# Sample attention: value rows and probabilities as two fp16 halves, in a ring of two

## The chip, the cores and the metric

The kernel runs on one core of a Trainium2 chip. The metric is the device time of one execution in microseconds (us), as the median of several runs. The engines are named as the profile names them: PE (TensorE), ACT (ScalarE), DVE (VectorE), POOL (GpSimd) and SP (SyncE, which only issues DMAs here).

## What is computed

The kernel is one inference step of a decoder layer for a prompt of 512 tokens and 8 sample tokens. The change touches one piece of it: the attention of the 8 samples. For each sample an indexer has picked 256 of 4097 positions. Their keys and values are gathered from a paged cache, and each of 8 heads (4 heads share one of 2 key/value heads) attends to them:

```python
k_sel = jnp.where(is_new, k[b_ix, new_ix], cache_k[layer, phys, off])
v_sel = jnp.where(is_new, v[b_ix, new_ix], cache_v[layer, phys, off])
...
logits = jnp.einsum('btngd,btknd->btngk', qg, k_sel) * A_HEAD_DIM ** -0.5
p = jax.nn.softmax(jnp.where(valid, logits, -jnp.inf), axis=-1)
o = jnp.einsum('btngk,btknd->btngd', p, v_sel)
```

Here b runs over 8 samples, n over 2 key/value heads, g over the 4 heads of a group, k over the 256 selected positions and d over 128. The changed piece is the last line, the product of the probabilities and the gathered values.

## The kernel before

All projections are computed with fp16 halves. A weight tile of 2048x128 arrives in `raw` (two slots). ACT writes its high half into `wsp` with a scaled copy (`hi`, L1135). DVE writes the remainder into the low half with a scalar_tensor_tensor (`lo`, L1524). PE then runs 96 matmuls of 128x260 per tile (`project_step`, L602), which is six for each of 16 steps of the contraction. SP loads the next tile into the slot that `lo` has freed (L338).

Each engine runs its own program in the order in which it is written, and semaphores join them. The order is written out by hand. The long attention stages of PE are filled with steps of projections: `gate_part(n)` runs the next n steps of a gate tile, six matmuls each.

The stage in question has these steps:

- POOL gathers. `gather(m)` issues two indirect DMAs (L507) of 128 rows by 256 numbers. m = 0 to 7 are the keys and m = 8 to 15 the values of sample m - 8. All go to `kv_sel`, a ring of three places in tile `UA`. A gather of the values of sample b >= 3 waits until the value product of sample b - 3 has released its place (semaphore `so_ps`).
- PE transposes the keys (L825) and forms the logits (L831). DVE and ACT turn them into probabilities in `Ls` (L1895 to L1908).
- PE transposes the probabilities (L836 to L838). ACT copies them from PSUM to `PTs_s` (L1341), and the probability of the newest position to `tmpS` (L1340).
- For each sample b, PE runs four value products (L848): two key/value heads by two halves of 128 positions, fp32 weights of 128x128, four columns. They take the gathered rows as they arrived. After samples 0 to 5 it also transposes four columns of convolution rows (L856), which ACT copies out (L1346) and stores with two DMAs (L1348, L1349). Then it runs one step of `gate_part`, or two from sample 5 on.
- When all eight are done, DVE adds the newest position's term (L1917). PE waits for that (`so_sb`) after the last gate step. The last gate step also ends gate tile 15, which ACT evacuates (L1160).

The names in the rows are those of the tiles: `mb` and `pj` are PSUM, `idx` holds the probabilities, `UA` the gathered rows, `gsm` the convolution rows, `vn` the prompt's values (no longer needed here).

Of the kernel before, what the change touches and what calls it, by code (L numbers as in the profile page):

```python
# [5 lines left out]
ALU = mybir.AluOpType  # L6
ACT = mybir.ActivationFunctionType
F32 = mybir.dt.float32
BF16 = mybir.dt.bfloat16
F16 = mybir.dt.float16  # L10
# [4 lines left out]
P = 128  # L15
D = 2048
KT = D // P
NP = 512
NS = 8
T = NP + NS  # L20
# [49 lines left out]
def build(nc, x_prompt, x_sample, cache_k, cache_v, cache_kidx, state_conv, state_ssm, page_table, pre_norm,  # L70
          post_norm, w_in, idx_k_norm, conv_w, a_log, dt_bias, gdn_norm, w_pa, w_pb, w_o,
          y_p, y_s, k_p, v_p, kidx_p, conv_p, ssm_p, k_s, v_s, kidx_s, conv_s, ssm_s):
    with ExitStack() as ctx:
# [107 lines left out]
        PTs_s = idf[:, 512:640].rearrange("p (h c) -> p h c", h=2)  # L181
# [16 lines left out]
        nrm_s = vnf[:, 896:1024]  # L198

# [109 lines left out]
        def gate_group(f):  # L309

            return G_H + f if f < 8 else G_A + f - 8 if f < 16 else G_G + f - 16
# [117 lines left out]
        def _(pool):  # L429
# [68 lines left out]
            def gather(m):  # L498
                if m >= 3:
                    prev = m - 3  # L500
                    if prev < NS:
                        pool.wait_ge(sk_ps, prev + 1)
                    else:
                        pool.wait_ge(so_ps, prev - NS + 1)
# [45 lines left out]
        def _(pe):  # L550
# [290 lines left out]
            pe.wait_ge(sp_sb, 1)  # L841
            for b in range(NS):
                m_ = NS + b
                pe.wait_ge(rows_in[m_ % 3], 32 * (m_ // 3 + 1) + KROWS[m_ % 3])
                for n in range(AKV):
                    for half in range(2):
                        c = b * AH + n * GRP
                        m = te.matmul(mb[3][:, c:c + GRP], kv_sel[:, m_ % 3, half, n * HD:n * HD + HD],  # L848
                                      PTs_s[:, half, c:c + GRP], start=(half == 0), stop=(half == 1))
# [248 lines left out]
        def _(act):  # L1098
# [237 lines left out]
            sc.activation(Ls, Ls, ACT.Exp, bias=cols[0:64, 16:17], scale=A_SCALE, accum_out=cols[0:64, 17:18]).then_inc(s_exp, 1)  # L1336
            done = gate_group(14) + 1
# [3 lines left out]
            sc.activation(PTs_s.rearrange("p h c -> p (h c)"), mb[2][:, 0:128], ACT.Copy).then_inc(sp_sb, 1)  # L1341

            for q in range(6):
                act.wait_ge(cv_ps, q + 1)
# [149 lines left out]
        def _(dve):  # L1494
# [413 lines left out]
            ve.tensor_scalar(Ls, Ls, cols[0:64, 17:18], None, ALU.mult).then_inc(s_p, 1)  # L1908
            lo(0, G_A + 9)
            dve.wait_ge(sp_sb, 1)  # L1910
            tS = tmpS.rearrange("p (b h) -> p b h", b=NS)
# [3 lines left out]
            link(ve.memset(cols[:, 60:62], 0.0))  # L1915
            dve.wait_ge(so_ps, NS)
            ve.tensor_tensor(UA[:, 0:8, NP:T].rearrange("p h b -> p b h"), mb[3][:, 0:64].rearrange("p (b h) -> p b h", b=NS),  # L1917
# [272 lines left out]
```

## Time and profile before

| | us |
|---|---|
| median of 3 runs | 1848.02 (1847.61, 1848.02, 1865.17) |
| the profiled execution | 1849.9 |
| its span in the trace | 1848.2 |
| PE busy in the span | 1761.1 |
| DVE, ACT, POOL busy | 910.7, 589.9, 240.1 |

The span is what the trace covers. The profiled execution took 1.7 us more than that. The stage in question lies in the trace between 936 and 965 us.

### The profile page before, as it was taken

To read this page: it belongs to the slowest core of one execution; us is meant where nothing else is said; L and a number is where in the kernel's file an instruction comes from. 1 tells how busy PE (TensorE), PEld (TensorE's weight loads), DVE (VectorE), ACT (ScalarE), POOL (GpSimd) and SP (SyncE) were. 2 spreads that over 40 slices of the span, in tenths; PEclk is the share of its full clock that TensorE was granted. 3 is DMA by queue.
4 is the path that set the end of the run, shared out by engine and by line. 5 is a ranking of instruction groups with operands and counts; after the bars stand their busy time and mean duration, and the time that the engine had idled before them with its cause. 6 is when DMAs were issued, how large, how long until landed. Compare 5 with 4: busy or idle time off the path is not lost.

```text
span 1848.2 us, 37025 instructions
## 1 busy us (share of the span) xinstructions
PE 1761.1 (95%) x15481; PEld 1488.2 (81%) x15481; DVE 910.7 (49%) x1735; ACT 589.9 (32%) x962; POOL 240.1 (13%) x306
## 2 busy tenths in 40 slices
PE   5999998999999999999999999999999999999997
PEld 4888884888888888877676888888887888888886
DVE  6221227445687887845313444444444455552224
ACT  5212226333222322334437222222225322222333
POOL 4574001720000000020230000000000000100000
PEclk9999999999999999999989999999998999999999
DMA  8254341433333333322232222222223245554334
GB/s 248 84 144 129 91 102 44 135 110 95 92 104 102 91 91 102 80 78 78 82 89 69 52 71 71 71 71 71 71 71 88 70 133 162 167 159 122 100 99 182
DMA packets 291167, 187.99 MB, mean 102 GB/s; under 512 B 12399, under 2 KB 276848, under 8 KB 289202
## 3 DMA queue, kind: packets, MB, share of 16 engines
q1 hardware_dynamic: 267190, 154.77, 30.5%
q0 software_dynamic: 7168, 16.80, 3.1%
q10 hardware_dynamic: 16692, 14.75, 2.4%
q8 instruction: 88, 1.44, 0.3%
q14 instruction: 29, 0.24, 0.0%
HBM read 167.44 MB, written 19.03 MB: 101 GB/s over the span
## 4 chain that ended last, share of the span: by engine, by line
PE 85%; DVE 7%; ACT 4%; issue 2%; DMA 1%; ACTq 0%; POOL 0%; DVEq 0%; SPq 0%
PE pj L602 66%; PE mb L923 3%; PE mb L913 2%; ACT wsp L1135 2%; DVE wsp L1524 2%; DVE idx L1631 2%; PE mb L932 1%; PE pj L581 1%; PE pj L1063 1%; PE pj L800 1%; PE mb L982 1%; PE mb L691 1%; DMA UA<-in_x_prompt_dram 1%; PE mb L790 1%; PE mb L782 1%
## 5 line engine op out<-in xcount | busy, mean ns | idle before, releaser
L602 PE MATMUL pj<-hT,wsp 128*128 128x260 f16 x8640 | 1037.8, 275 | 11.9 <-ACT UA L1160 3.4
L602 PEld LDWEIGHTS pj<-hT,wsp 128*128 128x128 f16 x8640 | 840.5, 98 | 161.9 <-issue 33.5
L1524 DVE SCALAR_TENSOR_TENSOR wsp<-raw,wsp 128x2048 f16<-128x2048 f32 x120 | 274.5, 2288 | 243.4 <-ACT wsp L1135 230.6
L1135 ACT ACTIVATE wsp<-raw 128x2048 f16<-128x2048 f32 x121 | 230.3, 1903 | 130.1 <-PE pj L602 88.9
L602 PE MATMUL pj<-UB,wsp 128*128 128x260 f16 x2112 | 240.9, 274 | 0.0
L602 PEld LDWEIGHTS pj<-UB,wsp 128*128 128x128 f16 x2112 | 203.4, 97 | 34.7 <-issue 3.6
L481 POOL DMA_INDIRECT UB<-in_cache_kidx_dram,off_i x128 | 146.6, 1146 | 228.4 <-PE mb L691 153.2
L602 PE MATMUL pj<-UA,wsp 128*128 128x260 f16 x768 | 88.4, 273 | 0.7 <-issue 0.7
L602 PEld LDWEIGHTS pj<-UA,wsp 128*128 128x128 f16 x768 | 74.3, 97 | 12.5 <-issue 1.0
L1160 ACT ACTIVATE UA<-pj 128x520 f32 (+1 forms) x28 | 16.9, 604 | 203.5 <-PE pj L602 196.0
L2128 DVE TENSOR_TENSOR UA<-mb,hT 128x512 f32<-128x512 f32 (+1 forms) x18 | 11.4, 631 | 114.1 <-ACT hT L1457 107.4
L1993 DVE COPY UA<-mb 128x512 f32<-128x512 f32 x40 | 27.7, 692 | 78.2 <-PE mb L923 78.2
L526 POOL TENSOR_SCALAR_AFFINE_SELECT idx<-vn 128x512 f32<-128x512 f32 x8 | 16.2, 2028 | 372.1 <-ACT vn L1379 372.1
L1384 ACT ACTIVATE UA<-mb 128x512 f32<-128x512 f32 x40 | 23.9, 597 | 121.0 <-PE mb L932 121.0
L1272 ACT ACTIVATE gsm<-pj 128x11 f32 (+1 forms) x24 | 4.3, 181 | 181.3 <-PE pj L602 181.3
L1700 DVE SCALAR_TENSOR_TENSOR kIT<-UB,parT,kIT 128x509 f32<-128x509 f32 (+2 forms) x72 | 54.0, 750 | 9.3 <-DVE kIT L1696 3.1
L496 POOL DMA_DIRECT2D sel_i<-UA x8 | 4.4, 579 | 414.1 <-DVE UA L1845 414.1
L923 PE MATMUL mb<-UA 128*128 128x128 f32 (+1 forms) x384 | 51.8, 278 | 0.3
L923 PEld LDWEIGHTS mb<-UA 128*128 128x128 f32 x384 | 46.6, 191 | 5.3 <-ACT UA L1384 2.4
L542 POOL TENSOR_TENSOR UA<-gsm 128x512 f16<-128x512 f16 x16 | 16.6, 1040 | 213.3 <-PE mb L1000 153.5
L1160 ACT ACTIVATE idx<-pj 128x520 f32<-128x520 f32 x14 | 8.5, 604 | 108.7 <-PE pj L602 108.7
L913 PE MATMUL mb<-qm,UA 128*128 128x128 f32 x320 | 42.7, 276 | 0.0
(481 smaller groups left out, 1825.0 us busy)
## 6 DMA issues: line engine op xcount, KB each, us to landing
raw<-in_w_in_dram SPq DMA_DIRECT2D x92, 1024.0 KB
raw<-in_w_o_dram SPq DMA_DIRECT2D x16, 1024.0 KB
raw<-in_w_pa_dram SPq DMA_DIRECT2D x16, 512.0 KB
raw<-in_w_pb_dram SPq DMA_DIRECT2D x16, 512.0 KB
gates<-kIT ACTq DMA_DIRECT2D x16, 260.0 KB, 2.1
idx<-gates SPq DMA_DIRECT2D x16, 260.0 KB, 2.9
UA<-in_x_prompt_dram SPq DMA_DIRECT2D x4, 1024.0 KB, 12.5
UB<-in_state_ssm_dram POOLq DMA_DIRECT2D x16, 256.0 KB, 5.8
```

What stands on the lines that cost most here:

```text
L481: g.indirect_dma_start(out=kraw[b % 5][:, c, :], out_offset=None, in_=kidx_rows, in_offset=bass.IndirectOffsetOnAxis(ap=off_i[:, 16 * b + ...
L581: m = te.matmul(pj[pair][:, half, 0:HALF], wsp[:, slot, ws, k, :], hT[:, k, xs, half * HALF:half * HALF + HALF], start=(k == 0 and ws + xs ...
L602: m = te.matmul(pj[pair][:, half, 0:HALF], wsp[:, slot, ws, k0 + k, :], rhs[:, k, xs, half * HALF:half * HALF + HALF], start=(k == 0 and w ...
L913: m = te.matmul(mb[3][:, c * P:c * P + P], Mb[2 * (s % 2)][:, c, :], Yt[:, c, :], start=True, stop=True)
L923: m = te.matmul(mb[0][:, c * n:c * n + n], MT[:, c, :], M[:, c, 0:n], start=True, stop=True)
L1135: sc.activation(wsp[:, slot, 0, :, :].rearrange("p k n -> p (k n)"), raw[:, slot, :, :].rearrange("p k n -> p (k n)"), ACT.Copy, scale=W_S ...
L1160: sc.activation(dst.rearrange("p (h n) -> p h n", h=2), pj[pair][:, :, 0:HALF], func, scale=UNSC).then_inc(proj_evac, 1)
L1384: sc.activation(Mb[2 * (s % 2) + 1], mb[1][:, :].rearrange("p (c n) -> p c n", c=4), ACT.Copy).then_inc(g_mt, 1)
L1524: ve.scalar_tensor_tensor(out=wsp[:, slot, 1, :, :].rearrange("p k n -> p (k n)"), in0=raw[:, slot, :, :].rearrange("p k n -> p (k n)"), s ...
L1631: ve.scalar_tensor_tensor(out=idx[:, t, 0:L], in0=rel[:, n % 4, 0:L], scalar=w, in1=idx[:, t, 0:L], op0=ALU.mult, op1=ALU.add).then_inc(id ...
L1700: ve.scalar_tensor_tensor(out=cvt[:, d:NP], in0=chan[:, 0:NP - d], scalar=w_conv(j), in1=cvt[:, d:NP], op0=ALU.mult, op1=ALU.add).then_inc ...
L1993: ve.tensor_copy(Mb[2 * (s % 2)], mb[0][:, :].rearrange(c4, c=4)).then_inc(g_m, 1)
```

## The change

The value products read fp16 halves in place of fp32 numbers. ACT writes the high half of a sample's 256 gathered rows (`v_high`, one activation 128x512) into one of two places of `V16`, which lies in `vn`. DVE writes the low half there (`v_low`, one scalar_tensor_tensor 128x512). The probabilities are split in the same way, from PSUM: ACT writes the high halves (in place of the copy to `PTs_s`), DVE the low ones. Per value head and half of the positions PE runs two fp16 matmuls: the high rows times both halves of the probabilities (8 columns), and the low rows times the high half (4 columns). That is eight matmuls per sample in place of four. At the end DVE adds the two sums with their scale (two operations more).

The waits change with it. A value product waits for `v_low` of its sample (`kp_lo`). The gather of sample b + 3 waits for `v_low` of sample b and no longer for its value product. `v_high` of sample b waits for the value product of b - 2, because `V16` has two places. PE waits for both halves of the probabilities (`sp_sb` at 2).

```diff
--- before.py
+++ after.py
@@ -178,7 +178,9 @@
         KTs = QS[:, 2048:2562].rearrange("p (n c) -> p n c", n=2)
         kv_sel = QS[:, 2562:2562 + 1536].rearrange("p (s h c) -> p s h c", s=3, h=2)
         Ls = idf[0:64, 0:257]
-        PTs_s = idf[:, 512:640].rearrange("p (h c) -> p h c", h=2)
+        P16 = idf[:, 512:640].bitcast(F16).rearrange("p (h g s x) -> p h g s x", h=2, g=16, s=2)
+        P16_g = idf[:, 512:640].bitcast(F16).rearrange("p (g s x) -> p g s x", s=2, x=4)
+        o_sum = idf[:, 512:576]
         tmpS = idf[:, 640:704]
 
 
@@ -196,6 +198,7 @@
         rr = vnf[:, 640:768]
         vnew = vnf[:, 768:896]
         nrm_s = vnf[:, 896:1024]
+        V16 = [vnf[:, x:x + 512].bitcast(F16).rearrange("p (s n) -> p s n", s=2) for x in (0, 512)]
 
         cvt = kIT[:, :]
         gate = [kIT[:, :], stT[:, :, :].rearrange("p a b -> p (a b)")[:, 0:T]]
@@ -501,7 +504,7 @@
                     if prev < NS:
                         pool.wait_ge(sk_ps, prev + 1)
                     else:
-                        pool.wait_ge(so_ps, prev - NS + 1)
+                        pool.wait_ge(kp_lo, 32 + prev - NS + 1)
                 b = m % NS
                 for half in range(2):
                     g.indirect_dma_start(out=kv_sel[:, m % 3, half, :], out_offset=None,
@@ -838,15 +841,17 @@
             te.matmul(mb[2][:, 128:192], Ls[:, 256:257].broadcast_to([64, P]), ident[0:64, 0:64],
                       start=True, stop=True).then_inc(sp_ps, 1)
             gate_part(1)
-            pe.wait_ge(sp_sb, 1)
+            pe.wait_ge(sp_sb, 2)
             for b in range(NS):
-                m_ = NS + b
-                pe.wait_ge(rows_in[m_ % 3], 32 * (m_ // 3 + 1) + KROWS[m_ % 3])
+                pe.wait_ge(kp_lo, 32 + b + 1)
                 for n in range(AKV):
+                    g_ = AKV * b + n
                     for half in range(2):
-                        c = b * AH + n * GRP
-                        m = te.matmul(mb[3][:, c:c + GRP], kv_sel[:, m_ % 3, half, n * HD:n * HD + HD],
-                                      PTs_s[:, half, c:c + GRP], start=(half == 0), stop=(half == 1))
+                        v0 = half * 256 + n * HD
+                        te.matmul(mb[3][:, 8 * g_:8 * g_ + 8], V16[b % 2][:, 0, v0:v0 + HD],
+                                  P16[:, half, g_, :, :].rearrange("p s x -> p (s x)"), start=(half == 0), stop=False)
+                        m = te.matmul(mb[3][:, 8 * g_:8 * g_ + 4], V16[b % 2][:, 1, v0:v0 + HD],
+                                      P16[:, half, g_, 0, :], start=False, stop=(half == 1))
                 m.then_inc(so_ps, 1)
                 if b < 6:
 
@@ -1334,13 +1339,25 @@
             gate_out_tile(14, gate[0], 1, whole=False)
             act.wait_ge(s_max, 1)
             sc.activation(Ls, Ls, ACT.Exp, bias=cols[0:64, 16:17], scale=A_SCALE, accum_out=cols[0:64, 17:18]).then_inc(s_exp, 1)
+
+            def v_high(b):
+                m_ = NS + b
+                act.wait_ge(rows_in[m_ % 3], 32 * (m_ // 3 + 1) + KROWS[m_ % 3])
+                if b >= 2:
+                    act.wait_ge(so_ps, b - 1)
+                sc.activation(V16[b % 2][:, 0, :], kv_sel[:, m_ % 3, :, :].rearrange("p h c -> p (h c)"), ACT.Copy,
+                              scale=X_SC).then_inc(kp_sb, 1)
+            v_high(0)
             done = gate_group(14) + 1
             hi(0, 16 * ((done + 1) // 2 + 1), done)
             act.wait_ge(sp_ps, 1)
             link(sc.activation(tmpS, mb[2][:, 128:192], ACT.Copy))
-            sc.activation(PTs_s.rearrange("p h c -> p (h c)"), mb[2][:, 0:128], ACT.Copy).then_inc(sp_sb, 1)
+            sc.activation(P16_g[:, :, 0, :], mb[2][:, 0:128].rearrange("p (g x) -> p g x", x=4), ACT.Copy,
+                          scale=1024.0).then_inc(sp_sb, 1)
+            v_high(1)
 
             for q in range(6):
+                v_high(q + 2)
                 act.wait_ge(cv_ps, q + 1)
                 rows = QS[0:11, 512 * q:512 * q + 512] if q < 4 else idf[0:11, 704 + 512 * (q - 4):704 + 512 * (q - 3)]
                 sc.activation(rows, mb[q % 2][0:11, :], ACT.Copy).then_inc(cv_sb, 1)
@@ -1906,15 +1923,30 @@
             dve.wait_ge(s_exp, 1)
             link(ve.reciprocal(cols[0:64, 17:18], cols[0:64, 17:18]))
             ve.tensor_scalar(Ls, Ls, cols[0:64, 17:18], None, ALU.mult).then_inc(s_p, 1)
+
+            def v_low(b):
+                dve.wait_ge(kp_sb, 32 + b + 1)
+                ve.scalar_tensor_tensor(out=V16[b % 2][:, 1, :], in0=kv_sel[:, (NS + b) % 3, :, :].rearrange("p h c -> p (h c)"),
+                                        scalar=X_SC, in1=V16[b % 2][:, 0, :], op0=ALU.mult, op1=ALU.subtract).then_inc(kp_lo, 1)
+            v_low(0)
             lo(0, G_A + 9)
             dve.wait_ge(sp_sb, 1)
+            ve.scalar_tensor_tensor(out=P16_g[:, :, 1, :], in0=mb[2][:, 0:128].rearrange("p (g x) -> p g x", x=4), scalar=1024.0,
+                                    in1=P16_g[:, :, 0, :], op0=ALU.mult, op1=ALU.subtract).then_inc(sp_sb, 1)
             tS = tmpS.rearrange("p (b h) -> p b h", b=NS)
             for n in range(AKV):
                 ve.tensor_tensor(tS[:, :, n * GRP:n * GRP + GRP], tS[:, :, n * GRP:n * GRP + GRP],
                                  UA[:, U_V + n, NP:T].unsqueeze(2).broadcast_to([P, NS, GRP]), ALU.mult)
             link(ve.memset(cols[:, 60:62], 0.0))
+            for b in range(1, NS):
+                v_low(b)
             dve.wait_ge(so_ps, NS)
-            ve.tensor_tensor(UA[:, 0:8, NP:T].rearrange("p h b -> p b h"), mb[3][:, 0:64].rearrange("p (b h) -> p b h", b=NS),
+            o_ps = mb[3][:, 0:P].rearrange("p (g s x) -> p g s x", s=2, x=4)
+            o_g = o_sum.rearrange("p (g x) -> p g x", x=4)
+            link(ve.tensor_scalar(o_g, o_ps[:, :, 1, :], 1.0 / (1024.0 * X_SC), None, ALU.mult))
+            link(ve.scalar_tensor_tensor(out=o_g, in0=o_ps[:, :, 0, :], scalar=1.0 / (1024.0 * X_SC), in1=o_g,
+                                         op0=ALU.mult, op1=ALU.add))
+            ve.tensor_tensor(UA[:, 0:8, NP:T].rearrange("p h b -> p b h"), o_sum.rearrange("p (b h) -> p b h", b=NS),
                              tS, ALU.add).then_inc(so_sb, 1)
             lo(1, G_A + 10)
 
```

On ACT, from the exponential of the sample probabilities (L1336 before, L1341 after) to the first convolution copy. Before:

```order
L1336 ACTIVATE idx,cols<-idx,cols 64x257 [waits s_max]
L1135 ACTIVATE wsp<-raw 128x2048 [waits proj_done,w_slot0]
L1340 ACTIVATE idx<-mb 128x64 [waits sp_ps]
L1341 ACTIVATE idx<-mb 128x128 [waits act_c]
L1346 ACTIVATE UA<-mb 11x512 [waits cv_ps]
L1348 DMA out_dram<-UA 3x512 [waits cv_sb]
L1349 DMA out_dram<-UA 8x512
```

After, where L1348 is `v_high` into tile `vn`:

```order
L1341 ACTIVATE idx,cols<-idx,cols 64x257 [waits s_max]
L1348 ACTIVATE vn<-UA 128x512 [waits rows_in2]
L1140 ACTIVATE wsp<-raw 128x2048 [waits proj_done,w_slot0]
L1354 ACTIVATE idx<-mb 128x64 [waits sp_ps]
L1355 ACTIVATE idx<-mb 128x32x4 [waits act_c]
L1348 ACTIVATE vn<-UA 128x512 [waits rows_in0]
L1348 ACTIVATE vn<-UA 128x512 [waits so_ps,rows_in1]
L1363 ACTIVATE UA<-mb 11x512 [waits cv_ps]
L1365 DMA out_dram<-UA 3x512 [waits cv_sb]
L1366 DMA out_dram<-UA 8x512
```

`v_high` of sample 0 stands ahead of the weight tile's `hi`, that of sample 1 behind the probabilities, and that of sample 2 ahead of the first convolution copy; from there one stands ahead of each convolution copy.

On DVE, from the last step of the softmax (L1908 before, L1925 after) to the sum at the end of the stage. Before:

```order
L1908 TENSOR_SCALAR idx<-idx,cols 64x257 [waits dve_c]
L1524 SCALAR_TENSOR_TENSOR wsp<-raw,wsp 128x2048 [waits w_hi]
L1913 TENSOR_TENSOR idx<-idx,UA 128x8x4 [waits sp_sb]
L1913 TENSOR_TENSOR idx<-idx,UA 128x8x4
L1915 MEMSET cols 128x2
L1917 TENSOR_TENSOR UA<-mb,idx 128x8x8 [waits so_ps,dve_c]
```

After, where L1929 is `v_low` and L1934 writes the low halves of the probabilities:

```order
L1925 TENSOR_SCALAR idx<-idx,cols 64x257 [waits dve_c]
L1929 SCALAR_TENSOR_TENSOR vn<-UA,vn 128x512 [waits kp_sb]
L1541 SCALAR_TENSOR_TENSOR wsp<-raw,wsp 128x2048 [waits w_hi]
L1934 SCALAR_TENSOR_TENSOR idx<-mb,idx 128x32x4 [waits sp_sb]
L1938 TENSOR_TENSOR idx<-idx,UA 128x8x4 x2
L1940 MEMSET cols 128x2
L1929 SCALAR_TENSOR_TENSOR vn<-UA,vn 128x512 [waits kp_sb,dve_c]
L1929 SCALAR_TENSOR_TENSOR vn<-UA,vn 128x512 [waits kp_sb] x6
L1946 TENSOR_SCALAR idx<-mb 128x64 [waits so_ps]
L1947 SCALAR_TENSOR_TENSOR idx<-mb,idx 128x64 [waits dve_c]
L1949 TENSOR_TENSOR UA<-idx 128x8x8 [waits dve_c]
```

`v_low` of sample 0 stands ahead of the weight tile's `lo`; the low halves of the probabilities and the other seven `v_low` stand behind it.

## Rows read from the trace of the kernel before

**Rows 1.** The page, busy us of each engine and share of the span.

```profile
PE 1761.1 (95%) x15481; PEld 1488.2 (81%) x15481; DVE 910.7 (49%) x1735; ACT 589.9 (32%) x962; POOL 240.1 (13%) x306
```

**Rows 2.** Chain that ended last, 905 to 985 us: start, length, what.

```profile
941.58 5.72 DMA UA<-in_cache_v_dram,sel_i
...
947.34 1.87 PE mb L848 x8
949.21 0.87 PE mb L856 x4
950.09 1.30 PE pj L602 x6
951.38 1.50 PE mb L848 x8
...
964.77 0.61 ACT kIT L1160
```

**Rows 3.** Timeline of PE, 930 to 985 us: start, length, line, idle before.

```profile
938.61 1.05 PE L848 MATMUL mb<-idx,UA 128*128 128x4 f32 x8 [0.31 <-ACT idx L1341]
939.52 0.60 PE L856 MATMUL mb<-ident,gsm 128*11 128x128 f32 x4
939.95 0.83 PE L602 MATMUL pj<-hT,wsp 128*128 128x260 f16 x6
940.63 0.95 PE L848 MATMUL mb<-idx,UA 128*128 128x4 f32 x8
...
943.78 0.83 PE L602 MATMUL pj<-hT,wsp 128*128 128x260 f16 x6
947.34 1.87 PE L848 MATMUL mb<-idx,UA 128*128 128x4 f32 x8 [2.73 <-DMA UA<-in_cache_v_dram,sel_i]
```

**Rows 4.** Windows: engines' busy us, then granted clock (PEclk), DMA share, GB/s.

```profile
947.00:960.50 13.50, 13.16 (x64) 10.98 (x65) 0.00 (x0) 1.76 (x3) 4.31 (x5) 0.50 0.22 69
```

**Rows 5.** Timeline of ACT, 930 to 985 us.

```profile
936.24 1.89 ACT L1135 ACTIVATE wsp<-raw 128x2048 f16<-128x2048 f32 x1
...
938.27 0.28 ACT L1341 ACTIVATE idx<-mb 128x128 f32<-128x128 f32 x1
```

**Rows 6.** Timeline of DVE, 930 to 985 us.

```profile
938.17 2.29 DVE L1524 SCALAR_TENSOR_TENSOR wsp<-raw,wsp 128x2048 f16<-128x2048 f32 x1 [1.26 <-ACT wsp L1135]
940.38 0.28 DVE L1913 TENSOR_TENSOR idx<-idx,UA 128x32 f32<-128x32 f32 x2
```

**Rows 7.** Lines L1168 and L1514, quarters of a weight tile: least, median, longest ns.

```profile
L1168 ACT ACTIVATE wsp<-raw x12: 617/618/622, 834.6 to 892.8; 128x512 f16<-128x512 f32 x12
...
L1514 DVE SCALAR_TENSOR_TENSOR wsp<-raw,wsp x12: 680/682/683, 838.4 to 896.4; 128x512 f16<-128x512 f32 x12
```

**Rows 8.** Timeline of PE, 320 to 345 us: indexer scores, fp16.

```profile
326.63 1.35 PE L702 MATMUL pj<-UB 128*128 128x32 f16 x48
327.83 5.53 PE L602 MATMUL pj<-hT,wsp 128*128 128x260 f16 x48
```

**Rows 9.** Timelines of DVE and POOL, indexer stage, and POOL, this stage.

```profile
329.46 2.29 DVE L1524 SCALAR_TENSOR_TENSOR wsp<-raw,wsp 128x2048 f16<-128x2048 f32 x1
...
330.28 2.29 POOL L481 DMA_INDIRECT UB<-in_cache_kidx_dram,off_i  x1 [0.30 <-issue]
...
939.93 1.34 POOL L507 DMA_INDIRECT UA<-in_cache_v_dram,sel_i  x1 [6.32 <-PE mb L848]
941.58 0.95 POOL L507 DMA_INDIRECT UA<-in_cache_v_dram,sel_i  x1 [0.30 <-issue]
```

**Rows 10.** Timeline of PE at two other gaps, and windows just behind each.

```profile
95.95 8.30 PE L602 MATMUL pj<-hT,wsp 128*128 128x260 f16 x58 [2.46 <-DVE wsp L1524]
...
98.00:99.00 1.00, 1.00 (x6) 0.72 (x5) 0.02 (x1) 0.00 (x0) 0.83 (x1) 0.50 1.08 332
...
319.49 0.63 PE L691 MATMUL mb<-ident,UB 128*128 128x128 f32 x4 [2.26 <-DVE UB L1637]
...
320.00:321.00 1.00, 1.00 (x12) 0.87 (x10) 1.00 (x2) 0.68 (x2) 0.69 (x1) 1.00 0.23 74
```

## The prediction

> **What bounds the kernel now.** I read the page first: TensorE (PE) is busy for 95% of the span [rows 1]. So the projections set the time, and a change of another stage can win only what that stage makes PE lose. Next comes the chain of waits for the stage of the value products. It shows three things in a row: PE waits for the gathered values of sample 3 until 947.34, then PE alone is on the chain until ACT evacuates gate tile 15 at 964.77, and the PE pieces in that stretch are long [rows 2]. The timeline of PE shows the same pieces before the wait: a value product takes 0.91 us of the stream (938.61 to 939.52), the convolution transposes 0.43, a gate step 0.68 [rows 3]. Behind the wait they take 1.50, 0.87 and 1.30 [rows 2]. The windows give the reason: from 947.0 to 960.5 the granted clock is 0.50, which is 1.2 GHz of 2.4, although PE is busy for 13.16 of these 13.5 us [rows 4]. What the engine did before was to stand still for 2.73 us [rows 3]. So the stage from 938.61 to 964.7 loses time in two ways: the wait for sample 3, and some 6.5 us of slow clock behind it (half of 13.16, since each piece takes about twice as long). This is all that the change can win back or make worse. After 965 the stream of projections goes on as before and only shifts.
>
> **The value products on PE.** Removed are 64 records of fp32 (32 products, two records each), at 0.91 us for the eight of a sample at full clock and 1.50 at half [rows 2, 3]. Added are eight fp16 products per sample, with 8 or 4 columns. The trace has no such shape. The nearest is the indexer's score in fp16, with weights of the same 128x128 and 32 columns: 48 of them take 1.20 us of the stream (326.63 to 327.83), which is 0.025 each [rows 8]. So I take 0.20 us per sample at full clock and 0.40 at half. The upper end is the price of fp32, 0.91 and 1.50. At 0.20 the pieces of a sample up to the fifth come to 0.20 + 0.43 + 0.68 = 1.31 us, and to 0.40 + 0.87 + 1.30 = 2.57 at half clock.
>
> **The start of the products.** `v_high` of sample 0 goes ahead of the weight tile's `hi` on ACT, which started at 936.24 [rows 5]. It costs 0.62 (a quarter tile of the same shape) [rows 7], so `hi` runs from about 936.8 to 938.7. The copies of the probabilities follow until about 939.1 [rows 5]. `v_low` of sample 0 costs 0.68 [rows 7] and lies in DVE's idle 1.26 us ahead of `lo` [rows 6], from 936.9 to 937.6. Then `lo` takes 2.29, now from 938.7 to 941.0 [rows 6]. The low halves of the probabilities stand behind it (about 0.25, by the small operations of 0.28 for two) [rows 6], and PE now waits for them. The first product starts at about 941.3 in place of 938.61, and PE stands still for 3.0 us where it stood for 0.31 [rows 3]. This is the new wait of the change. It costs 2.7 us here, and the question is what it delays. Queued behind it on PE are the first convolution transposes and gate steps, nothing else; POOL no longer waits for the product.
>
> **The gathers.** The pair of sample 3 was issued at 939.93 and 941.58 and landed 4.8 us after the second had ended (942.53 to 947.30) [rows 2, 9]. Now it waits for `v_low` of sample 0, so it starts at 937.6, and its second half at 938.9, inside `lo`. A gather that starts while this operation runs is held: the one at 330.28 ended 0.82 after the `lo` that started at 329.46, and the one at 939.93 took 1.34, ending 0.81 after its `lo` [rows 6, 9]. So the second half ends at about 941.8, only 0.7 earlier than before, and lands at 946.6. `v_high` and `v_low` (0.62 + 0.68) then stand between landing and product, and the product of sample 3 starts at about 948.0, 0.7 later than now. PE has done three samples by 941.3 + 3 x 1.31 = 945.2, so it stands still again, for 2.8 us at full clock. With the clock at half it is ready at 949.0 and doesn't wait.
>
> The rest is one loop: gather (2.2 us of issue, 0.3 between pairs), 4.8 to land, 1.3 to split, and the next gather of that place. Sample 4 waits for `v_low` of sample 1, which stands behind `lo` on DVE (942.2): issued by 944.7, landed 949.5, split 950.8. Sample 5: 947.2, 952.0, 953.3. Sample 6, held by the split of sample 3 at 948.0: 950.2, 955.0, 956.3. Sample 7, held by that of sample 4 at 950.8: 953.0, 957.8, 959.1. Behind it come 0.20 and two gate steps of 0.68, so **the gathers end the stage at about 960.7**. At full clock PE alone would be done earlier.
>
> At half clock from 948.0 PE's own pieces are 2.57 for sample 3 (950.6), 2.57 from 950.8 for sample 4 (953.4), 0.40 + 0.87 + 2.60 for sample 5 (957.2), and 3.0 each for samples 6 and 7: **963.2 if the clock never rises**. Now it rose in the middle of the samples with two gate steps, at 960.5 [rows 4]. I take the middle of the two ends, 961.9. That is 2.8 us less than 964.7.
>
> **What is covered.** The two added operations of the sum at the end (some 0.3 us each) lie under the last two gate steps (1.36); without that cover they cost 0.6. On ACT the seven later `v_high` stand ahead of the convolution copies, which PE needs one sample later; the copies are late only when the rows are, and then PE waits for the same rows. `hi` and `lo` of the next tile are 0.5 us later, and PE takes that tile only after 965. The freed slot's load starts 0.5 later, with 20 us to spare.
>
> **A rule against the trace.** The trace holds a gather during `lo`, as said [rows 9]. The Trainium skill (SBUF — State Buffer, "Who interferes with whom") says that a DVE instruction with two SBUF inputs contends with a GpSimd instruction that reads SBUF and not with one that only writes, and infers that writing descriptors needs the write side alone. By that rule the second half would be issued at 939.8, and it makes the second rival below; the trace speaks against it.
>
> **The rivals.**
> 1. *Slower: the clock falls at the new wait and stays down.* Gaps of 2.73, 2.46 and 2.26 us stand in the trace; behind the first two the clock was 0.50, behind the third it was 1.00 [rows 3, 4, 10]. A gap of 3.0 at 938.3 is longer than all of them, and rows 4 show half clock for as long as products and transposes take most of the time. The Trainium skill (TensorE: Matmul & The Clock Gate, Part 1) says that the default state is the throttled one and that activity releases it; rows 4 agree as far as a busy engine stayed at 0.50. If x is a sample's product at half clock, the stage ends at 941.3 + 5(x + 2.17) + (x + 3.47) + 2(x + 2.60) = 960.8 + 8x. At x = 0.40 that is 964.0; from x = 0.49 on the kernel is slower than before. With x = 0.80 (each weight load costing four times what rows 8 say) it is 967.2, which is 2.5 us slower; with the 1.50 of fp32 972.8, 8.1 slower.
> 2. *More gained: the gather of sample 3 isn't held.* It lands at 944.6 and its product starts at 945.9, with a gap of 0.7 and no reason for the clock to fall there. The loop through sample 4 still ends the stage at about 960.4: 4.3 us less.
> 3. *No change: what PE gains, the longer way from landing to product takes.* Each landing adds 1.3 us of splitting. If the later gathers are held by `v_low` as well (each up to 0.8 longer, on the two turns of the loop that count), and the clock is low, the stage ends within 1 us of 964.7.
>
> **How the numbers follow.** The profiled execution took 1849.9 us, 1.9 above the median of 1848.02 (its span is 1848.2). With 2.8 less it would take 1847.1, and the median 1845.2. Rival 1 gives a median of 1850.5 (up to 1856), rival 2 1843.7, rival 3 1847.0 to 1849.0. Chances: forecast 0.60 (end of the stage between 960.7 and 963.5, median 1844.0 to 1846.8), rival 1 0.13, rival 2 0.13, rival 3 0.14. The range 1842.5 to 1849.0 takes in the forecast and rivals 2 and 3. A measurement of this kernel tells about 1%, 18 us, from no change; the whole stage is 27 us long and no case comes near that: faster by over 1% 0.01, within 1% 0.98, slower by over 1% 0.01.
>
> **What would show it.** In the changed profile: PE's gap ahead of the first product at about 3.0 us, ended by DVE; eight products in 0.2 us at full clock; the second half of sample 3's gather lengthened by `lo`; PE's or its weights' waits ended by `v_low` for samples 3 to 7; gate tile 15 evacuated at about 962. The prediction is wrong if the first gap is short, if the products cost more than 0.5 us at half clock, or if the gathers of samples 4 to 7 aren't what ends the stage while the clock is full.

## The result, and the profile after

The changed kernel took 1839.31 us (median of 20 runs, 1837.42 to 1859.23) beside 1849.55 of the kernel before (20 runs). The ratio is 0.9947, with a 95% interval of 0.9927 to 0.9968. That is some 10 us less, where 2.8 were forecast. The profiled execution took 1843.01 us, its span 1841.3.

The lines are shifted: the projections are L605 now, the value products L851 and L853, `hi` L1140, `v_high` L1348, `v_low` L1929, `lo` L1541, the low halves of the probabilities L1934, the evacuation L1165. The stage came 2.09 us later in this execution (its first probability transpose at 939.05, before at 936.96). From that transpose to the evacuation of gate tile 15 it took 27.8 us before and 20.4 after.

PE's timeline after, 938 to 961 us, only the first record of a sample's eight products (samples 0, 3, 4, 5, 7); it answers [rows 3] (`v_high` took 0.63 us and `v_low` 0.69, as the quarters of [rows 7] had it):

```profile
943.33 0.19 PE L851 MATMUL mb<-idx,vn 128*128 128x8 f16 x1 [2.94 <-DVE idx L1934]
...
949.99 0.17 PE L851 MATMUL mb<-idx,vn 128*128 128x8 f16 x1
...
951.85 0.18 PE L851 MATMUL mb<-idx,vn 128*128 128x8 f16 x1 [0.39 <-DVE vn L1929]
...
953.66 0.18 PE L851 MATMUL mb<-idx,vn 128*128 128x8 f16 x1 [0.33 <-DVE vn L1929]
...
957.68 0.18 PE L851 MATMUL mb<-idx,vn 128*128 128x8 f16 x1 [0.32 <-DVE vn L1929]
```

The wait of 2.73 us at sample 3 is gone, and one of 2.94 stands ahead of the first product. The clock fell at its end, but for half as long as before. Windows of the profile after (engines' busy us, granted clock, DMA share, GB/s), to compare with [rows 4]:

```profile
943.00:949.50 6.50, 6.17 (x50) 4.49 (x51) 2.61 (x8) 2.32 (x4) 4.69 (x6) 0.50 0.87 236
949.50:959.50 10.00, 8.86 (x106) 6.84 (x103) 3.50 (x7) 4.43 (x9) 3.92 (x4) 1.00 0.29 85
```

The chain of waits after, 935 to 961 us, answers [rows 2]:

```profile
940.77 0.96 DVE wsp L1541
...
942.98 0.28 DVE idx L1934
...
943.51 0.70 DVE vn L1929
...
944.48 0.94 POOL UA L510
...
945.73 4.69 DMA UA<-in_cache_v_dram,sel_i
...
950.44 0.64 ACT vn L1348
...
951.10 0.70 DVE vn L1929
...
952.07 0.95 POOL UA L510
...
953.32 2.92 DMA UA<-in_cache_v_dram,sel_i
...
956.27 0.64 ACT vn L1348
...
956.93 0.70 DVE vn L1929
...
958.03 1.38 PE pj L605 x12
...
959.49 0.61 ACT kIT L1165
```

From sample 3 on PE was alone on the chain before; now the chain goes through `lo`, the gather of sample 4, its split, the gather of sample 7 and its split. The two gathers are alike but for their landings. From the end of the second issue (0.94 and 1.11 us on POOL) to the data it took 945.73 + 4.69 - 946.67 = 3.75 us for sample 4 and 953.32 + 2.92 - 954.43 = 1.81 for sample 7. Between them SP's load of the next weight tile (1 MB) was in flight. Its issue, with `lo`, which frees its slot, and the gather that `lo` held (timelines of SP, DVE and POOL after; compare [rows 6, 9]):

```profile
943.16 0.37 SPq L341 DMA_DIRECT2D raw<-in_w_in_dram  x1
```

```profile
940.77 2.29 DVE L1541 SCALAR_TENSOR_TENSOR wsp<-raw,wsp 128x2048 f16<-128x2048 f32 x1 [1.11 <-ACT wsp L1140]
```

```profile
941.18 2.71 POOL L510 DMA_INDIRECT UA<-in_cache_v_dram,sel_i  x1 [0.30 <-issue]
...
953.32 1.11 POOL L510 DMA_INDIRECT UA<-in_cache_v_dram,sel_i  x1 [0.30 <-issue]
```

In the kernel before the same load was issued at 940.55, while POOL issued the first half of sample 3's gather, which landed 4.8 us after its second issue had ended [rows 2, 9] (timeline of SP, before):

```profile
940.55 0.37 SPq L338 DMA_DIRECT2D raw<-in_w_in_dram  x1
```

### The profile page after: what moved, and what is told of

The parts are those of the page before. It is cut to its first block, busy times and chain, and to the rows that moved or that the text cites. A ratio compares the mean times of both kernels' runs of the same rounds, so it can differ in the third digit from the quotient of the medians.

```text
span 1841.3 us, 37050 instructions
## 1 busy us (share of the span) xinstructions
PE 1753.6 (95%) x15481; PEld 1479.3 (80%) x15481; DVE 916.9 (50%) x1746; ACT 594.3 (32%) x970; POOL 241.3 (13%) x306
## 4 chain that ended last, share of the span: by engine, by line
PE 85%; DVE 7%; ACT 4%; issue 2%; DMA 1%; ACTq 0%; POOL 0%; DVEq 0%; SPq 0%
PE pj L605 65%; PE mb L928 3%; PE mb L918 2%; ACT wsp L1140 2%; DVE wsp L1541 2%; DVE idx L1648 2%; PE pj L584 1%; PE mb L937 1%; PE pj L1068 1%; PE pj L803 1%; PE mb L987 1%; PE mb L694 1%; DMA UA<-in_x_prompt_dram 1%; PE mb L793 1%; PE mb L785 1%
## 5 line engine op out<-in xcount | busy, mean ns | idle before, releaser
L605 PE MATMUL pj<-hT,wsp 128*128 128x260 f16 x8640 | 1036.2, 275 | 11.9 <-ACT UA L1165 3.4
L605 PEld LDWEIGHTS pj<-hT,wsp 128*128 128x128 f16 x8640 | 839.7, 98 | 161.9 <-issue 34.3
L1541 DVE SCALAR_TENSOR_TENSOR wsp<-raw,wsp 128x2048 f16<-128x2048 f32 x120 | 274.5, 2288 | 245.5 <-ACT wsp L1140 232.8
L1140 ACT ACTIVATE wsp<-raw 128x2048 f16<-128x2048 f32 x121 | 230.3, 1903 | 130.1 <-PE pj L605 71.4
L605 PE MATMUL pj<-UB,wsp 128*128 128x260 f16 x2112 | 240.9, 273 | 0.0
L605 PEld LDWEIGHTS pj<-UB,wsp 128*128 128x128 f16 x2112 | 203.2, 97 | 34.8 <-issue 3.6
L605 PE MATMUL pj<-UA,wsp 128*128 128x260 f16 x768 | 88.4, 273 | 0.7 <-issue 0.7
L605 PEld LDWEIGHTS pj<-UA,wsp 128*128 128x128 f16 x768 | 74.3, 97 | 12.4 <-issue 1.0
L1165 ACT ACTIVATE UA<-pj 128x520 f32 (+1 forms) x28 | 16.9, 604 | 203.0 <-PE pj L605 195.5
L1165 ACT ACTIVATE idx<-pj 128x520 f32<-128x520 f32 x14 | 8.5, 604 | 108.7 <-PE pj L605 108.7
```

Of the source, the lines that this page charges most:

```text
L605: m = te.matmul(pj[pair][:, half, 0:HALF], wsp[:, slot, ws, k0 + k, :], rhs[:, k, xs, half * HALF:half * HALF + HALF], start=(k == 0 and w ...
L1140: sc.activation(wsp[:, slot, 0, :, :].rearrange("p k n -> p (k n)"), raw[:, slot, :, :].rearrange("p k n -> p (k n)"), ACT.Copy, scale=W_S ...
L1165: sc.activation(dst.rearrange("p (h n) -> p h n", h=2), pj[pair][:, :, 0:HALF], func, scale=UNSC).then_inc(proj_evac, 1)
L1541: ve.scalar_tensor_tensor(out=wsp[:, slot, 1, :, :].rearrange("p k n -> p (k n)"), in0=raw[:, slot, :, :].rearrange("p k n -> p (k n)"), s ...
```

## The experiments

"Stage" is from the first probability transpose to the evacuation of gate tile 15 in the profiled execution. "Half clock" is the time at 1.2 GHz inside it; half of that is lost where PE itself sets the pace. Medians are those of all runs. Ratios, with their intervals, are to the kernel before on the same chip (its median there 1848.86, 1849.12 or 1849.92). Across chips it is the ratios that compare.

| kernel | stage | half clock | median | ratio, 95% interval |
|---|---|---|---|---|
| before | 27.8 | 13.7 | 1849.55 | |
| changed | 20.4 | 6.8 | 1839.31 | 0.9947, 0.9927 to 0.9968 |
| before, load later | 22.3 | 3.4 | 1847.65 | 0.9990, 0.9963 to 1.0017 |
| before, five places | 18.5 | 0 | 1837.65 | 0.9932, 0.9901 to 0.9963 |
| changed, late gather | 22.9 | 6.8 | 1847.0 | 0.9979, 0.9949 to 1.0009 |
| changed, load later | 20.8 | 3.4 | 1839.55 | 0.9956, 0.9927 to 0.9985 |
| changed, again | 20.3 | 6.8 | 1838.64 | 0.9927, 0.9901 to 0.9953 |
| double products | 20.4 | 6.8 | 1839.14 | 0.9944, 0.9917 to 0.9972 |
| `lo` behind split 2 | 21.4 | 6.8 | 1845.02 | 0.9990, 0.9955 to 1.0024 |
| the same, load later | 20.1 | 3.4 | 1840.55 | 0.9943, 0.9920 to 0.9966 |
| four places, `hi` first | 22.9 | 6.8 | 1844.15 | 0.9984, 0.9949 to 1.0018 |
| the same, load later | 18.2 | 0 | 1842.42 | 0.9954, 0.9923 to 0.9986 |
| `lo` behind split 6 | 19.5 | 3.4 | 1844.16 | 0.9978, 0.9948 to 1.0007 |
| four places, `lo` behind split 6 | 17.3 | 0 | 1835.25 | 0.9906, 0.9879 to 0.9933 |

**Before, with the load later.** The next tile's load waits for the last value product.

```diff
                     split_free(4 * i + (base + u - 1))
+                    if base == G_D and u == 2:
+                        sp.wait_ge(so_ps, NS)
                     load(u % 2, w_in_v[:, :, bass.ds(col + P * u + 4 * P * i, P)])
```

> The kernel before, with one wait more on SP: the weight tile that was loaded from 940.55 us on, beside the gathers of the value rows, is loaded only when all value products are done. Theory A (what the stage loses is one gap of PE and the half clock behind it) together with theory C (a gather lands late because it shares the DMA engines with that load): the gather of sample 3 lands some 2 to 3 us after its issue has ended, not 4.8; PE's gap ahead of its product falls from 2.73 to under 1 us, the clock stays at 1.00, and the stage, from the first transpose of the probabilities (936.96) to the evacuation of gate tile 15 (964.77), shrinks from 27.8 to about 20.5 us: median 6 to 8 us under the kernel before, with no fp16 product at all. If the landing time is the gather's own, the stage stays at 27 to 28 us and the median within 1 us. Theory B (the gain comes from the earlier release of the gathers) expects the second as well, since the release is as before.

The wait at sample 3 is gone; 0.35 us stand ahead of sample 4 and 1.23 ahead of sample 5 (PE's timeline):

```profile
949.13 1.05 PE L850 MATMUL mb<-idx,UA 128*128 128x4 f32 x8 [0.35 <-DMA UA<-in_cache_v_dram,sel_i]
```

Sample 3's rows landed 1.8 us after their issue (946.55, by the semaphore in the trace) in place of 4.8. So the load, not the gather by itself, made the 4.8 us that the prediction took for every landing. The stage is 5.5 us shorter, but stops at 22.3 us where 20.5 were expected: the clock fell all the same, for 3.4 us behind the gap of 1.23. The median gained nothing that can be told, where 6 to 8 us were expected.

**Before, with five places for the gathered rows.** fp32 products as before. Samples 3 and 4 go into `vn`, free here, and wait for nothing.

```diff
-                if m >= 3:
-                    prev = m - 3
...
+                if 3 <= m < NS + 3:
+                    pool.wait_ge(sk_ps, m - 2)
+                elif m >= NS + 5:
+                    pool.wait_ge(so_ps, m - NS - 4)
```

> The kernel before with its fp32 products, but five places for the values: samples 3 and 4 are gathered into the tile that the fp16 halves take in the changed kernel, with no wait for a product; samples 5 to 7 wait for the products of samples 0 to 2. Theory A: no gap ahead of sample 3, the clock stays at 1.00, and PE alone sets the stage: 0.3 us of gap, five samples of 0.91 + 0.43 + 0.68, one of 2.70 and two of 2.27, so the stage is about 19 us in place of 27.8 (the changed kernel: 20.4). The median is 7 to 10 us under the kernel before, about that of the changed kernel. A rival that puts the gain on the fp16 products (half as long at either clock) expects at most a third of it, 2 to 3 us.

No gap, no half clock, and PE alone on the chain; a sample's products are 0.79 us of it (chain of waits):

```profile
944.10 0.79 PE mb L859 x8
944.89 0.46 PE mb L867 x4
945.35 0.67 PE pj L613 x6
...
954.91 0.61 ACT kIT L1171
```

18.5 us plus the gap of 2.7 plus half of 13.7 us gives 28.0; the kernel before took 27.8. This accounts for its whole stage, and a kernel without fp16 gets as much as the change does. The load still made two of its gathers late (4.7 and 3.2 us for samples 5 and 6), but PE did not wait for them.

**Changed, with the gathers released late.** The gather of sample b + 3 waits for the value product again.

```diff
-                        pool.wait_ge(kp_lo, 32 + prev - NS + 1)
+                        pool.wait_ge(so_ps, prev - NS + 1)
```

> The changed kernel, with the gather of sample b + 3 released by the value product of sample b again, as before the change. Theory B (the earlier release by the low halves is what gained): the loop gets longer by the product's lag in each turn and the stage goes back to 25 to 28 us, the median to within 3 us of the kernel before. Theory A: the release of sample 3 moves from 939.65 to about 943.7 in the changed kernel's trace, but its second half was held until 943.9 anyway; the landing moves by some 2 us, later ones by 1 to 2. Stage 21 to 24 us, median 4 to 9 us under the kernel before.

The gap ahead of the first product stays 2.94 and one of 1.24 comes at sample 3 (PE's timeline):

```profile
949.55 0.18 PE L851 MATMUL mb<-idx,vn 128*128 128x8 f16 x1 [1.24 <-DVE vn L1929]
```

The stage is 2.4 us longer than with the change. That is theory A (21 to 24 us) and not theory B (25 to 28): of the 7.4 us of the stage the earlier release makes 2.4. How the other 5 divide over the shorter products and the rest of the change is not shown, as no run has the change's waits with fp32 products. The ratio went back to 0.9979, but its interval overlaps with that of the changed kernel.

**Changed, with the load later** (the two lines of above).

> The changed kernel, with the weight tile's load held back until all value products are done, as in the run on the kernel before. Theory C: the gathers of samples 3 and 4, which took 3.7 and 3.8 us from the end of their issue to landing, land in 2 to 3 us; sample 3's product comes a little earlier, and the stage ends with the issue of the gathers and the splits: 18.5 to 20 us in place of 20.4. The clock still falls behind the gap of 2.94 us ahead of the first product. Median 0 to 2 us under the changed kernel. If the landing is the gather's own, no change at all: stage 20 to 21 us.

Sample 4's gather now lands 1.83 us after its issue (945.59 + 2.78 - 946.54) in place of 3.75; chain of waits:

```profile
945.59 2.78 DMA UA<-in_cache_v_dram,sel_i
...
953.77 2.69 DMA UA<-in_cache_v_dram,sel_i
```

But the stage is no shorter. POOL issues the eight gathers of samples 4 to 7 nearly one behind the other, 1.25 us for each (2.5 a sample, while PE needs 1.3), and two that started beside a `v_low` took longer (1.37 and 1.21).

**Double products.** Every fp16 product is issued twice.

```diff
+                        te.matmul(mb[3][:, P + 8 * g_:P + 8 * g_ + 8], V16[b % 2][:, 0, v0:v0 + HD],
+                                  P16[:, half, g_, :, :].rearrange("p s x -> p (s x)"), start=(half == 0), stop=False)
```

> Each fp16 value product is issued twice, the second time into columns that nobody reads: 64 more instructions with weights of 128x128. If a sample's products cost 0.2 us as measured, a sample now takes 0.4 (0.8 at half clock), and the gathers hide it: the stage stays within 1 us of 20.4, the first gap stays 2.9. If the stage is bound by PE's own pieces, it grows by 1.7 us or more. If small products keep the clock down (the first rival of the prediction), the half clock lasts clearly longer than 6.8 us and the stage reaches 23 us or more.

Stage and half clock are those of the changed kernel: 64 more products cost nothing that can be seen. PE's waits take them up: those of 0.39, 0.33 and 0.32 us ahead of samples 4, 5 and 7 shrink to one of 0.20.

**`lo` behind the splits of samples 1 and 2.**

```diff
             v_low(0)
-            lo(0, G_A + 9)
             dve.wait_ge(sp_sb, 1)
...
             for b in range(1, NS):
+                if b == 3:
+                    lo(0, G_A + 9)
                 v_low(b)
```

> The operation lo of the next weight tile, 2.3 us on DVE, goes from ahead of the low halves of the probabilities to behind the value splits of samples 1 and 2. Theory 1 (the new wait costs what it lasts and halves the clock behind it): PE's first gap falls from 2.94 to 1.0 to 1.5 us (the copies on ACT end about 2 us earlier than lo), the clock stays at 1.00, the gather of sample 3 takes 0.94 us for each half (2.71 for the second one now), and the stage ends 2 to 4 us earlier than the changed kernel's 20.4: 16.5 to 18.5 us. Theory 2 (the loop gather, landing, splits, product ends the stage whatever the first gap does): the stage keeps 19.5 to 20.5 us, since lo then holds a later gather or split, and the gap turns into a wait at samples 3 to 7. Full-clock part of the time (span times granted clock): 2 us less by theory 1, the same by theory 2.

The first gap fell to 1.16 as theory 1 has it, and came back as a wait at sample 4, as theory 2 has it; but the stage got longer, which neither has. The load now followed `lo` at 944.37, beside the gather of sample 4 (chain of waits and PE's timeline):

```profile
943.20 5.90 DMA UA<-in_cache_v_dram,sel_i
```

```profile
950.54 0.19 PE L851 MATMUL mb<-idx,vn 128*128 128x8 f16 x1 [4.12 <-DVE vn L1929]
```

**The same, with the load later.**

> The changed kernel with lo moved behind the splits of samples 1 and 2, as in the run before it, and the load of the next weight tile on SP held until the last value product. Theory 1 (a gather that is under way beside the 1 MB load lands late, and this took the place of the first gap): sample 4's gather lands 1.8 to 2.2 us after its last issue in place of 4.0, PE's gap ahead of sample 4 falls from 4.12 to 1.5 to 2.3 us, the half clock shrinks or goes, the stage takes 17 to 19.5 us in place of 21.3. Theory 2 (gathers that are issued in a row land late by themselves, or lo makes them late): gap and stage stay within 0.7 us of 4.12 and 21.3.

Sample 4 landed 1.8 us after its issue in place of 4.0, and its gap fell from 4.12 to 1.11. Gaps of 0.7 to 0.9 came at samples 5 to 7, the pace of POOL; the stage stayed above the expected 17 to 19.5 us.

**Four places, `hi` ahead of the exponential, `lo` behind split 2.** The fourth place lies where the keys' transposes were; sample 3's gather waits for the scores alone.

```diff
+                elif m == NS + 3:
+                    pool.wait_ge(sl_ps, NS)
+                elif m > NS + 3:
+                    pool.wait_ge(kp_lo, 32 + m - NS - 3)
...
+            done = gate_group(14) + 1
+            hi(0, 16 * ((done + 1) // 2 + 1), done)
             act.wait_ge(s_max, 1)
```

> The changed kernel with its two waits taken apart: lo behind the value split of sample 2, hi ahead of the exponential on ACT, and a fourth place for gathered values, so that the gather of sample 3 waits for nothing but the scores and that of sample b waits for the split of sample b-4. Theory 1 (gap, clock, and the release of the gathers are all that the stage loses): no gap over 1 us, no half clock, stage 15 to 16.5 us in place of 20.4, full-clock part 1 to 2 us below the changed kernel's and lost part some 4 us below, so a median 4 to 6 us below the changed kernel and a ratio of 0.989 to 0.993 to the kernel before. Theory 2 (landing times of the gathers end the stage, however early they are issued): gaps of 0.5 us or more stay ahead of samples 4 to 7 and the stage takes 18 us or more.

Theory 1 fell, and the length that theory 2 has came from one gather. The first gap is 0.17, but `lo` held the gather of sample 5 (2.77 us), and the load, issued at 944.57, ran beside its other half, which landed 5.55 us after its issue (chain of waits; PE's timeline):

```profile
942.53 2.77 POOL UA L523
...
945.61 6.70 DMA UA<-in_cache_v_dram,sel_i
```

```profile
953.74 0.19 PE L864 MATMUL mb<-idx,vn 128*128 128x8 f16 x1 [5.81 <-DVE vn L1941]
```

**The same, with the load later.**

> The kernel with four places and hi first, with the load of the next weight tile held until the last value product. Theory 1 (the load makes gathers late): sample 5's gather lands about 2 us after its last issue in place of 5.6, so PE's gap ahead of sample 5 falls from 5.81 to about 2 us; lo still holds its first half (2.8 us in place of 0.95). Stage 17 to 19.5 us in place of 22.9, half clock at most 3.4 us. Theory 2 (gathers are late for another reason): gap and stage stay within 0.7 us.

The gap fell from 5.81 to 3.44 us, less than forecast: the gather landed 3.2 us after its issue without the load. The clock did not fall behind this gap (PE's timeline; window):

```profile
951.38 0.18 PE L866 MATMUL mb<-idx,vn 128*128 128x8 f16 x1 [3.44 <-DVE vn L1943]
```

```profile
951.40:955.40 4.00, 3.74 (x46) 3.06 (x47) 1.39 (x2) 2.21 (x4) 0.74 (x1) 1.00 0.23 67
```

**`lo` behind the split of sample 6.** The condition `b == 3` of above becomes `b == NS - 1`, alone and with the four places.

> The changed kernel with lo alone moved, to the place between the value splits of samples 6 and 7; the load on SP follows lo by itself, so it is issued after the gathers. Theory 1 (first gap behind lo, held gathers and the load are the three losses): first gap 1.2 us, no gather over 1.5 us on POOL, landings of 1.8 to 2.2 us, no half clock, stage 16.5 to 18.5 us, full-clock part of the time 1 to 3 us below that of the changed kernel. Theory 2 (the loop gather, landing, splits, product ends the stage): gaps of 0.3 us or more stay at samples 3 to 7 and the stage takes 19 us or more.

> The kernel with four places and hi first, with lo moved to the place between the value splits of samples 6 and 7, so that no gather is held by lo or shares the queues with the load. Theory 1: no gap over 1.5 us, no half clock, stage 15 to 17 us, the full-clock part 1 to 3 us below that of the changed kernel, the lost part 3 to 6 us below, so a ratio of 0.989 to 0.993 to the kernel before. If something else holds the stage, it takes 18 us or more.

Alone: landings of 1.8 us, the first gap 1.15, and still 19.5 us, as theory 2 has it, since POOL starts on sample 3 only at 938.38 and needs until 951.63 for all five. The clock fell behind the gap of 1.15 (window):

```profile
940.50:943.90 3.40, 3.40 (x26) 2.45 (x25) 1.80 (x3) 2.26 (x4) 2.44 (x3) 0.53 0.31 87
```

With four places POOL starts on sample 3 before the exponential, and the stage takes 17.3 us, just above the expected 15 to 17, with no half clock (window and largest gaps):

```profile
939.00:955.00 16.00, 12.49 (x155) 9.83 (x154) 8.06 (x15) 6.96 (x13) 7.72 (x8) 1.00 0.34 89
```

```profile
950.41 0.18 PE L864 MATMUL mb<-idx,vn 128*128 128x8 f16 x1 [1.43 <-DVE vn L1941]
953.22 0.18 PE L864 MATMUL mb<-idx,vn 128*128 128x8 f16 x1 [1.09 <-DVE vn L1941]
```

`lo` is not out of the way even here. It stands ahead of sample 7's split, and the second of these gaps ends behind it (chain of waits):

```profile
950.36 2.20 DVE wsp L1553
952.56 0.61 DVE vn L1941
```

The kernel's median of 1835.25 is the lowest of all, but the intervals of the ratios overlap with those of the changed kernel and of the five places.

**The changed kernel again, and more profiles of both.** These were to tell where the rest of the gain comes from, since the stage gives 7.4 us and the medians differ by 10.

> The changed kernel as it is, once more, to see how far one execution stands for the others. If the first runs were typical, the ratio to the kernel before is 0.9927 to 0.9968 again (6 to 13 us), the stage from the first probability transpose to the evacuation of gate tile 15 takes 20 to 21 us (20.4 in the first profile, 27.8 before), PE's gap ahead of the first product is 2.9 us, and the granted clock is at half for 3.4 to 7 us behind it. If the gain was luck of the clock, the half clock lasts beyond 950 or the ratio's interval takes in 1.

> The kernel before, profiled once more. Theory 1 (the stretch 1400 to 1475 goes by chance of the clock, whatever the kernel): the loss there differs from the 8.5 us of the first profile by 3 us or more in at least one of the two new profiles. Theory 2 (it goes with the kernel): 7 to 10 us in both. The stage takes 27 to 29 us in both, with a gap of 2.7 us ahead of sample 3.

> The changed kernel, profiled once more. Theory 1: the loss between 1400 and 1475 us lies anywhere from 0 to 9 us. Theory 2: 0 to 5.3 us. The stage takes 20 to 21 us, with a first gap of 2.9 us.

> The kernel before, profiled a third time: as for the second profile.

> The changed kernel, profiled a fourth time: as for the third profile.

The stage repeats: 27.3 to 27.8 us in three profiles before, 20.2 to 20.4 in four after. The shortest, 20.2, is the one whose half clock lasted 3.4 us and not 6.8, so 3.4 us of half clock more or less move its end by 0.1 to 0.2 us (window over the stage of the third profile after):

```profile
938.29:958.53 20.24, 15.36 (x164) 11.55 (x164) 8.95 (x16) 9.24 (x16) 11.22 (x10) 0.92 0.45 124
```

The other place that differs most is the projections from 1400 to 1475 us, 440 us behind the changed code. (Two stretches of 3.4 us at half clock, near 986 and 1034, stand in three of the four profiles after and in none before; each loses 1.7 us.) Windows from 1400 to 1475, of before and its two further profiles, then of the four after, one kernel to a fence:

```profile
1400.00:1475.00 75.00, 73.47 (x546) 60.18 (x544) 29.91 (x47) 37.01 (x53) 2.04 (x2) 0.89 0.27 77
```

```profile
1400.00:1475.00 75.00, 72.63 (x564) 60.01 (x565) 30.64 (x54) 38.84 (x55) 3.52 (x4) 0.93 0.30 85
```

```profile
1400.00:1475.00 75.00, 74.16 (x437) 60.38 (x437) 23.93 (x43) 31.64 (x46) 2.15 (x3) 0.70 0.24 68
```

```profile
1400.00:1475.00 75.00, 73.47 (x571) 60.34 (x570) 35.51 (x57) 36.71 (x50) 3.08 (x3) 0.93 0.25 71
```

```profile
1400.00:1475.00 75.00, 73.47 (x615) 61.16 (x614) 37.08 (x60) 38.44 (x52) 3.08 (x3) 1.00 0.26 75
```

```profile
1400.00:1475.00 75.00, 73.47 (x616) 61.30 (x616) 38.04 (x61) 38.39 (x50) 3.08 (x3) 1.00 0.27 75
```

```profile
1400.00:1475.00 75.00, 73.47 (x616) 61.32 (x616) 37.82 (x61) 38.43 (x51) 3.08 (x3) 1.00 0.27 75
```

PE is as busy in all of them; the clock differs. Before lost 8.3, 5.3 and 22.5 us there (75 times the missing share), the changed kernel 5.3, 0, 0 and 0. By the expectations theory 2 fell, since the kernel before did not stay within 7 to 10 us, and theory 1 holds. The changed kernel's 0 to 5.3 fits both, so that it loses less there is seen in seven profiles and not proven.

## Why the prediction was wrong, step by step

- **What bounds the kernel.** Right for the stage: wait plus half clock was what it could give back with fp32 products, as the kernel with five places shows (18.5 us of PE's own pieces); with fp16 ones 17.3 was the least. That after 965 the projections go on as before and only shift did not hold: the time lost between 1400 and 1475 us differed.
- **The products.** Right: 0.21 us a sample at full clock (eight records of 0.027), 0.26 at half where 0.40 was taken. They are hidden, as doubling them showed.
- **The start.** Right: a gap of 2.94 us for 3.0, and the first product at 943.33 - 2.09 = 941.24 for 941.3. Ended by DVE's low halves behind `lo`.
- **Sample 3's gather.** Right for the issue: its second half took 2.71 us beside `lo` and ended at 943.89 - 2.09 = 941.8, as forecast. The Trainium skill (SBUF — State Buffer, "Who interferes with whom") says that a DMA that seems stalled by a DVE operation is one whose descriptors GpSimd writes, held up on the port. That agrees with 2.71 and 2.77 us beside `lo` and 0.94 alone. The rule quoted ahead of the result isn't shown wrong by this: the gather's own rows name `sel_i` as read, which lies in SBUF, so it is no instruction that only writes, as the prediction took it to be. The product at 947.9 for 948.0 is an accident: it waited for PE at half clock, while its split was done 1.0 us earlier (`v_low` of sample 3 ended at 948.97 in this trace, the product started at 949.99).
- **"4.8 to land".** This is the step that failed. The row came from a gather beside SP's load [rows 2, 9], and the prediction made it the price of every gather. In the changed kernel sample 4 took 3.75 us beside the load, sample 7 took 1.81 without it; in the other kernels landings without the load were mostly 1.8, those beside it up to 5.55. The loop itself was right (the chain goes through samples 4 and 7 as forecast), but it ended at 959.43 - 2.09 = 957.3 and not at 960.7: 3.4 us of the error. The Trainium skill (DMA: Bandwidth & Descriptors, "Queues, rings and completion order") says that each DMA engine takes turns between its queues, a packet at a time. The trace agrees in so far as the load is what makes the gather late: moving it alone took 3.75 us to 1.83. No run shows the turn-taking itself. The trace of the kernel before already held the other price: sample 6's second issue ended at 951.69, with no weight load in flight, and the DMA engines were done with its rows by 953.04 (DMA share in 40 slices of 0.1 us from 950.74 to 954.74; the last that is not 0 is the 23rd):

```profile
DMA  0002985392213000684395100000000000000000
```

- **"I take the middle of the two ends."** The second failure. It put 1.2 us on the chain for the half clock. The clock was back at 949.5, and while it was low the chain ran through DVE, POOL and the DMA, so it cost the end of the stage next to nothing (0.1 to 0.2 us for 3.4 us of it, as the third profile shows). Both errors are 4.6 us, and the stage gained 7.4 where 2.8 were forecast.
- **The rivals.** The first (clock stays down) did not come; at 0.26 us a product was below its threshold of 0.49. The row that it leaned on does not bear out that activity raises the clock: PE was busy for 13.16 of 13.5 us and stayed at 0.50 [rows 4]. The second came nearest in time (4.3 us less, measured 7.4), but its reason did not hold, since the gather was held. The third fell with the landings.
- **The rest.** A run's span times its mean granted clock is the part at full clock, and what is left of the span the part lost to the clock. When the changed kernel ran again, beside the kernel before on the same chip, the first fell by 2.5 us on average (1820.2 to 1817.7) and the second by 9.8 (29.6 to 19.8). In the first result the changed kernel had 1816.1 and 24.2; the kernel before had 1820.1 and 28.6 in its runs beside the first experiments. In the profiled stage the two parts fell by 4.0 and 3.4 us. So the stage accounts for all that became shorter at full clock, and what the medians gained beyond it, some 3 us, is of the clock by this account; the profiles put it at 1400 to 1475. Why the clock holds there more often is open. In all 18 profiles the stretch was free of loss exactly when the clock had been at half for some 3 us near 1030 (8 of 8, and 0 of the 10 others), so a change of this stage may move when the clock falls later. What moves it was not tried.

## What to carry to other kernels

Before taking a transfer's time for all others, look at what shared the DMA engines with it: a gather of the same size took 1.8 us or 5.5. An operation that is moved takes its followers along: `lo` moved the load that waited for it, and that cost more than the gap it closed. Try giving gathers another place before a faster consumer: here five places without fp16 got as much as the change, and four places with fp16 had the shortest stage only once `lo` and the load came behind the gathers.

## What the runs showed that was not expected

- The length of a gap does not by itself decide the clock: 3.44 us left it at 1.00, 1.15 us was followed by 0.53 (rows above), and 1.16 us in another kernel left it at full until the gap of 4.12.
- With the load later or behind the gathers, three gathers still took 2.8 to 3.2 us to land where others took 1.8; no run tells why.
- The clock fell to half in a stretch where PE was busy for 73.47 of 75 us.
